# Four waits of the dense stages in another order, a norm's first product by halves of k, and another split of the last norm

## The diff under test

Three places in the dense stages move instructions in an engine's order, and one moves turns into a piece; the norm's first product is cut; the last norm is split at 672 columns and loses a small operation. No operation is added elsewhere.

```diff
-LAST = COLS + 64
+LAST = COLS + COLS // 4 + 32
@@ ScalarE, normalise_last
-                act.wait_ge(centred, 2)
@@ ScalarE, dense stage A
             heads_out(1)
+            nc.scalar.preload_act_table_set(LOG_EXP)
+            root(0, half_values(0))
             high(17)
             heads_out(2)
-            nc.scalar.preload_act_table_set(LOG_EXP)
-            root(0, half_values(0))
+            mixed_high(1, 0, lambda k: pcol[:, 16 + k:17 + k])
             high(18)
-            mixed_high(1, 0, lambda k: pcol[:, 16 + k:17 + k])
@@ VectorE, layer_norm, final
-                    for t, cols, bank in ((0, slice(0, COLS), ps[:, 0, :]), (1, slice(COLS, LAST), ps[:, 3, 0:LAST - COLS])):
-                        V.scalar_tensor_tensor(x[:, t, cols], bank, mv[:, t, 0:1], ln2_gb[:, 0, cols],
-                                               ALU.subtract, ALU.mult).then_inc(centred, 1)
+                    V.scalar_tensor_tensor(x[:, 0, 0:COLS], ps[:, 0, :], mv[:, 0, 0:1], ln2_gb[:, 0, 0:COLS],
+                                           ALU.subtract, ALU.mult).then_inc(centred, 1)
...
-                    for t, half, end in ((0, 1, D), (1, 0, LAST)):
-                        cols = slice(half * COLS, (half + 1) * COLS)
-                        V.scalar_tensor_tensor(x[:, t, cols], ps[:, 2 * t + half, :], mv[:, t, 0:1], ln2_gb[:, 0, cols],
+                    for t, first, end in ((0, COLS, D), (1, 0, LAST)):
+                        if t == 1:
+                            dve.wait_ge(z_final, 1)
+                        bank = ps[:, 2 * t:2 * t + 2, :].rearrange("p b n -> p (b n)")
+                        V.scalar_tensor_tensor(x[:, t, first:end], bank[:, first:end], mv[:, t, 0:1], ln2_gb[:, 0, first:end],
                                                ALU.subtract, ALU.mult).then_inc(centred, 1)
-                        dve.wait_ge(centred, 3 + t)
+                        dve.wait_ge(centred, 2 + t)
@@ VectorE, dense stage A
             queries(1)
+            scores_masked(0)
             low(12)
-            scores_masked(0)
...
             state_out(2)
+            rms(0, 0, 2)
+            gated(0)
             low(17)
             state_out(3)
-            rms(0, 0, 2)
-            gated(0)
@@ TensorE, piece
-                    pe.wait_ge(x_hi_dve, 2 * call + part + 1)
+                    if i != A_PIECES:
+                        pe.wait_ge(x_hi_dve, 2 * call + part + 1)
...
-                    if i == number == 0:
+                    by_halves = number == 0 and i in (0, A_PIECES)
+                    if by_halves:
                         for ks in (range(2), range(2, HALF_K)):
                             if ks.start:
-                                pe.wait_ge(hi_ready, 1)
+                                pe.wait_ge(*((hi_ready, 1) if i == 0 else (x_hi_dve, 2 * call + part + 1)))
@@ TensorE, dense stage A
-            piece(15)
+            piece(15, (None, lambda: turn_half(0, 1)))
             outputs(3)
-            turn_half(0, 1)
@@ TensorE, dense stage B
             def outs_and_scores():
+                attention_scores(7)
                 attention_out(2)
                 attention_out(3)
-                attention_scores(7)
...
-            piece(32, (attend(None, (7,), (4, 5)), None, attend(None, (), (6, 7))))
+            piece(32, (attend(None, (7,), (4, 5)), attend(None, (), (6, 7))))
```

More of the change, by code:

```diff
@@ L1832, in piece @@
                                    start=c == 0 and k == 0, stop=k == HALF_K - 1, skip_group_check=True)
-                    for j in range(0 if i == number == 0 else 2):
+                    for j in range(0 if by_halves else 2):
                         bank = 4 + 2 * (n % 2) + j
```

## What the kernel has to compute

```python
for l in range(DEPTH):                       # 2
    if l < N_A_LAYERS:
        mix = hgrn2_mixer(x, a_w_in[l], lb_all[l], a_norm_g[l], a_w_out[l])
    else:
        k_sh, v_sh = shared_kv(x, kv_w)
        mix = diff_attention(x, k_sh, v_sh, b_w_q[j], b_lam[j], b_subln_g[j], b_w_out[j], lambda_init)
    x = layer_norm(DEEPNORM_ALPHA * x + mix, ln1_g[l], ln1_b[l])
    ffn = moe_ffn(x, router_w, router_b, moe_w_gate[l], moe_w_up[l], moe_w_down[l])
    x = layer_norm(DEEPNORM_ALPHA * x + ffn, ln2_g[l], ln2_b[l])
```

## Where the time went without the edit

| | us |
|---|---|
| median of 3 runs | 708.67 (708.18 to 710.12) |
| the profiled execution | 710.35 |
| its span, first to last instruction | 708.5 |
| TensorE busy | 692.6 (98%) |
| VectorE, ScalarE, GpSimd busy | 288.6, 231.8, 105.7 |
| moved by DMA | 246.16 MB, 347 GB/s over the span |

### Its profile

The page is one execution under the profiler, slowest core; times in us unless marked ns, Lnnn a source line. Parts: engine busy times, 40 slices in busy tenths (PEclk is TensorE's granted clock), DMA queues, the critical chain, the costliest instruction groups (busy, mean ns, idle before and its releaser), DMA issues.

```text
span 708.5 us, 13562 instructions
## 1 busy us (share of the span) xinstructions
PE 692.6 (98%) x5542; PEld 413.0 (58%) x5543; DVE 288.6 (41%) x540; ACT 231.8 (33%) x434; POOL 105.7 (15%) x69
## 2 busy tenths in 40 slices
PE   9999999999999999999999999999999999999994
PEld 7989888864235335335379987886423533533532
DVE  5589956583011112112067676668301111211205
ACT  4466457161111112012064566626111111201202
POOL 3015100019300000000213200001930000000023
PEclk9999999999999999999999999999999999999998
DMA  8999334889999999999999743488999999999992
GB/s 319 297 385 359 141 118 179 319 334 389 420 421 422 421 423 422 422 421 422 416 386 390 268 169 119 179 315 338 386 420 420 422 422 422 422 421 422 422 420 83
DMA packets 51447, 246.16 MB, mean 347 GB/s; under 512 B 6265, under 2 KB 6610, under 8 KB 26834
## 3 DMA queue, kind: packets, MB, share of 16 engines
q1 hardware_dynamic: 51410, 245.65, 86.7%
HBM read 244.58 MB, written 1.05 MB: 347 GB/s over the span
## 4 chain that ended last, share of the span: by engine, by line
PE 87%; DMA 8%; DVE 1%; ACT 1%; issue 1%; SPq 0%; POOL 0%; POOLq 0%; DVEq 0%; ACTq 0%
PE ps L2057 27%; PE ps L1847 15%; PE ps L2071 14%; PE ps L1842 13%; DMA tail<-in_moe_w_up 8%; PE ps L2019 4%; PE ps L2038 3%; PE ps L1797 2%; PE ps L1775 1%; PE ps L2027 1%; PE ps L2108 1%; DMA x_sb<-in_x 1%; ACT xT L856 1%; DVE stats L1664 1%; PE ps L1882 1%
## 5 line engine op out<-in xcount | busy, mean ns | idle before, releaser
L2057 PE MATMUL ps<-weights,scratch 128*32 128x512 f32 (+1 forms) x1536 | 167.8, 592 | 0.0
L2057 PEld LDWEIGHTS ps<-weights,scratch 128*32 128x32 f32 x1536 | 50.0, 110 | 113.8 <-issue 113.8
L2071 PE MATMUL ps<-weights,scratch 128*32 128x512 f32 (+1 forms) x1024 | 113.6, 594 | 0.0
L1187 DVE TENSOR_TENSOR ring_lo<-weights,w_hi 128x2048 fp32r<-128x2048 f32 x36 | 83.1, 2326 | 14.7 <-ACT w_hi L812 14.5
L1640 DVE TENSOR_TENSOR scratch<-ps,early 128x512 f32<-128x512 f32 x16 | 11.1, 692 | 183.9 <-PE ps L2057 183.9
L812 ACT ACTIVATE w_hi<-weights 128x2048 fp32r<-128x2048 f32 x35 | 66.6, 1915 | 25.6 <-PE ps L1847 15.6
L2071 PEld LDWEIGHTS ps<-weights,scratch 128*32 128x32 f32 x1024 | 31.5, 110 | 70.3 <-issue 70.3
L1652 DVE SCALAR_TENSOR_TENSOR rounded<-ps,gslot,rounded 128x512 fp32r<-128x512 f32 x32 | 24.0, 751 | 92.1 <-ACT rounded L1057 92.1
L2057 PE MATMUL ps<-tail,scratch 128*32 128x512 f32 (+1 forms) x512 | 56.8, 592 | 2.0 <-DMA tail<-in_moe_w_up 2.0
L1057 ACT ACTIVATE rounded<-ps,gslot 128x512 fp32r<-128x512 f32 x32 | 22.0, 688 | 88.9 <-PE ps L2071 88.9
L760 POOL TENSOR_TENSOR early<-rounded,gate_of 128x256 f32<-128x256 f32 x14 | 8.6, 616 | 280.8 <-PE ps L2126 279.9
(11 more groups left out here) (278 smaller groups left out, 973.4 us busy)
## 6 DMA issues: line engine op xcount, KB each, us to landing
weights<-in_moe_w_gate SPq DMA_DIRECT2D x64, 1024.0 KB, 15.4
weights<-in_moe_w_down SPq DMA_DIRECT2D x64, 1024.0 KB, 14.0
weights<-in_moe_w_up SPq DMA_DIRECT2D x32, 1024.0 KB, 15.0
tail<-in_moe_w_up SPq DMA_DIRECT2D x32, 1024.0 KB, 20.4
weights<-in_a_w_in SPq DMA_DIRECT2D x15, 1024.0 KB, 12.8
weights<-in_kv_w SPq DMA_DIRECT2D x8, 1024.0 KB, 15.3
weights<-in_a_w_out SPq DMA_DIRECT2D x4, 1024.0 KB, 14.6
weights<-in_b_w_q SPq DMA_DIRECT2D x4, 1024.0 KB, 15.1
```

Source lines behind the costliest of these rows:

```text
L1187: V.tensor_tensor(low_part(i), ring[:, piece_slot(i), :, :], w_hi[:, i % HI, :, :].bitcast(F32), ALU.subtract).then_inc(lo_ready, 1)
L2057: last = mm(ps[rows, bank, :], own[:, HALF_K * part + k, rows], w, start=part == 0 and k == 0, stop=part == 1 and k == HALF_K - 1)
L2071: last = mm(ps[rows, bank, :], hT[:, 2 * part + k, rows], w, start=part == 0 and k == 0, stop=part == 1 and k == 1)
```

## On the chip

The edit hardly moved the run time (-0.25%).

The changed kernel takes 707.11 us (median; 706.48 to 708.82) against 708.66 (708.18 to 711.07) before on the same chip: 1.55 us less, ratio 0.9975 [0.9968 to 0.9981]. The forecast was 706.2, 2.45 less: 707.11 lies inside the range of 704.9 to 707.7, but 2.45 lies outside the measured interval of 1.3 to 2.3 us. By the bound of 0.3% that the prediction worked with, the outcome is "the same", which had 0.43, and not "faster", which had 0.54; the interval is clear of no change.

A forecast was written before the change was run, and what follows sets the result against it. TensorE was taken to set the time nearly everywhere, with other engines and output DMAs forming the final chain. Gains of 1.30 + 0.50 + 0 + 0.15 + 0.35 + 0.15 = 2.45 us from 708.67 gave 706.2, range 704.9 to 707.7.

The forecast's parts named there:

- the dense terms: Both dense stages and the norm between the layers: gains of 1.30 + 0.50 + 0 + 0.15 + 0.35 = 2.30 us.
- The first rival: Expert stages: an unmoved weight stream takes back the 2.3 us gained ahead of them, giving 708.5 us; chance 0.08.
- the last norm: Tail: a small centring off the path and fewer GpSimd columns gain 0.15 us, bounds -0.3 and 0.45.
- Mask ahead of `low(12)`: Dense stage A: TensorE's stall before `scores(1)` goes whole, 1.3 us gained, bounds 1.0 to 1.3.
- Gate, root and turns: Dense stage A: the stop ahead of piece 16 goes, 0.5 us gained, bounds 0.31 to 0.58.
- the third rival: Piece 15: if `gated(0)` came no earlier, TensorE would wait inside the piece, 2.4 us lost, 709.1 us; chance 0.04.
- Halves of k: Piece 20: its first product may start earlier, but the third still waits for `low(20)`; 0 gained.
- `attention_scores(7)` first: Piece 30: the wait before two outputs is filled, but `heads_out(5)` ends later; 0.15 us gained, bounds -0.2 to 0.5.
- Outputs of piece 32 earlier: Pieces 32 and 33: the wait ahead of the turns goes, a short new stop comes; 0.35 us gained, bounds 0 and 0.5.
- If VectorE comes first: Last norm: VectorE's last operation runs ahead of GpSimd's second, VectorE ends at 705.25, GpSimd at 705.95; 0.15 us won.
- the second rival: Last norm: GpSimd goes first and VectorE's last operation waits; the tail loses 0.25 us, 706.6 us; chance 0.2.

## Afterwards

### Why the prediction was right and where it was wrong

**The views led to the right places.** TensorE sets the time of the dense stages, and a stop taken out there reached the end: 2.30 forecast for the dense terms, 2.24 measured with the old tail. The first rival, a weight stream that takes the gain back, fell: the DMA gap moved with TensorE. That 707.11 lies inside the range is owed to the range's width and not to the sum, which has the last norm wrong in sign.

**Mask ahead of `low(12)`:** 1.30 forecast, 1.29 in the trace. The next thing due, the mask for `scores(2)`, fitted as worked out.

**Gate, root and turns:** 0.50 forecast, 0.52 in the trace. The cover held, and when the third rival's condition was made true, TensorE stood inside piece 15 as it said. The size came out by luck, by two misses that cancel: the stop was 0.84, outside my bounds, and 0.34 came back inside piece 16. The bounds of 0.31 to 0.58 were read from a bracket behind a modelled end. In the same timeline of before, the two matmuls ahead of the stop start at 117.78 and piece 16 at 119.12, 1.34 later, where the same two take 0.46 to the next start in the trace of after (114.79 to 115.25): that gives 0.88.

**Halves of k:** 0 forecast, no difference measured, the 0.23 ahead of the third product unchanged.

**`attention_scores(7)` first:** the mechanism is right, the copy of `heads_out(5)` took over and the wait went ahead of the turns. The term was mis-sized: 0.15 forecast, 0.05 in the trace.

**Outputs of piece 32 earlier:** 0.35 forecast, 0.30 in the trace of the change, 0.35 alone, with the short stop ahead of `attention_out(6)` in its place.

**The last norm is the step that failed.** "If VectorE comes first" was taken as the likelier case, 0.15 won; GpSimd came first and the tail lost 0.55. That was the second rival, given 0.2. What it said of the engines came nearly true: the small operation left the path (4.01 us from the statistics to VectorE's 1024 columns before, 3.82 now); GpSimd was due to end at 705.05 and VectorE at 705.9 to 706.1, and moved to the times of before they end at 705.10 and 705.82. I had guessed the order by VectorE's shorter way, although the two were less than 0.1 us apart; a 0.2 for the rival was too little for a tie. And its price of 0.25 was less than half of the 0.55: I had counted that the second transfer goes out 0.4 later, but not that, right behind the other, it lands in 2.5 instead of 2.0. The rule that I cited from the Trainium skill, SBUF — State Buffer, section SBUF: two separate sides, that the first to come holds the shared pair for its whole instruction, is borne out here in both directions: GpSimd's 448 columns stretched to 2.07 and 1.52 by VectorE's (1.13 with VectorE's operand in the accumulators), and VectorE's 672 columns stretched to 1.64 by GpSimd's (0.92 with one operand in the accumulators). By that rule the first request decides, and with requests this close it gave the forecast no better chance than the second rival. The same section counts a VectorE operation among those that want the pair when it has two SBUF inputs; the kernels with one input in the accumulators agree, with GpSimd's 0.93 and 1.13 beside VectorE's work.

The sum with the terms as measured: 1.29 + 0.52 - 0.17 + 0.05 + 0.30 - 0.06 - 0.55 = 1.38, beside 1.55 by the medians; -0.17 is the experts of layer A and the norm behind them, -0.06 the way from piece 33 to the last statistics.

### What to carry to other kernels

Where two engines meet on something that only one can hold, work out when each asks; if that is closer than the trace can tell, price both orders, and look for an operand that avoids the meeting (here one left in the accumulators shortened the tail at the same split from 10.84 to 10.2 us). Follow the engines' ends through the queue of the transfers behind them: here the later engine ended sooner and the tail as a whole later. A step moved into the middle of a busy stretch is free only together with the moves that bring its input forward: the same turns were worth half a microsecond with them, and without them the kernel was 2.9 us slower, a part of it by a lower clock in the profiled execution. Size a stop on TensorE by the starts on both sides of it, not by the idle time in the bracket, which begins at a modelled end.

### What was not expected of the hardware

**The same instructions take another time in some executions.** The first matmuls in the profiled execution of before, and then in that of after:

```profile
5.55 1.94 PE L1775 MATMUL ps<-ident,x_sb 128*128 128x128 f32 x8 [0.71 <-DMA x_sb<-in_x]
7.42 1.97 PE L1803 MATMUL ps<-zeros 128*64 128x512 f32 x2
9.37 2.76 PE L1831 MATMUL ps<-x_hi,w_hi 128*128 128x256 f32 x16
```

```profile
5.19 1.35 PE L1775 MATMUL ps<-ident,x_sb 128*128 128x128 f32 x8 [0.35 <-DMA x_sb<-in_x]
6.47 1.07 PE L1803 MATMUL ps<-zeros 128*64 128x512 f32 x2
7.95 2.17 PE L1833 MATMUL ps<-x_hi,w_hi 128*128 128x256 f32 x16
```

This is TensorE's clock. The trace's first record of the granted clock, at full speed (2.4 GHz), begins at 10.46 us in before and at 5.79 in after; the 1.00 that the views print ahead of it stands for no record. In both traces the matmuls of the eight turns start 0.21 us apart ahead of that point and 0.11 behind it, so until then TensorE ran at half the clock (1.2 GHz). Ahead of the first line it had stood 0.71 us for its rows in before and 0.35 in after; why the clock rose later in one execution is open. With the start that came 0.36 later, this is the 1.7 us by which the profiled execution of before was longer, and why its 710.35 stood above the median of 708.67.

The kernel with the halves of k alone had a profiled execution of the same length, 710.29, with full speed on record from 5.91 on; it lost its time elsewhere, among the empty products of the norm between the layers, as its list of waits of TensorE says:

```profile
PE ps L1797 <- issue: 1.6, 1, 1.6
```

What TensorE stood for there is open. A difference of two profiled executions is therefore to be taken from a start that both have reached, not from their spans.

**A small output transfer took longer right behind another:** 224 KB behind 288 KB took 2.0 us when issued about 1 us later and 2.4 when issued right behind; 176 KB right behind 336 KB took 2.5.
